# v's first projection moved into the time in which x comes in, with four re-orderings around it

**Profile.** One profiled execution on the slowest core, in us unless ns is written; L12 is line 12 of the kernel. 1 busy time (PEld: TensorE's weight loads), 2 busy tenths in 40 slices (PEclk: granted clock), 3 DMA queues, 4 the chain that ended last, 5 costly groups with the idle time before them and its releaser, 6 DMA issues.

```text
span 396.5 us, 9037 instructions; the slowest of 8 cores (392.3 to 396.5 us)
## 1 busy us (share of the span) xinstructions
PE 360.1 (91%) x3666; PEld 311.0 (78%) x3666; DVE 242.7 (61%) x556; ACT 179.9 (45%) x357; POOL 155.0 (39%) x184
## 2 busy tenths in 40 slices
PE   0889997889999999899999989999799999999992
PEld 0646886668888687687988879899699999999991
DVE  7899897694956948858475653325733333333333
ACT  2874248126446254353533516403544444444443
POOL 8518357561602946700134210000444444444440
PEclk9999999898999989999899999999899999999998
DMA  7931100101910013000034111899979999889001
GB/s 227 319 139 56 53 2 1 55 2 25 340 64 2 2 48 114 0 2 4 2 107 142 72 57 55 238 331 357 288 269 291 323 320 339 309 311 319 26 0 53
DMA packets 13033, 56.13 MB, mean 142 GB/s; under 512 B 1728, under 2 KB 3008, under 8 KB 9920
## 3 DMA queue, kind: packets, MB, share of 16 engines
q1 hardware_dynamic: 12704, 55.40, 41.4%
q10 hardware_dynamic: 288, 0.16, 0.3%
HBM read 55.03 MB, written 0.52 MB: 140 GB/s over the span
## 4 chain that ended last, share of the span: by engine, by line
PE 69%; DVE 11%; DMA 6%; ACT 5%; issue 5%; POOL 3%; SPq 0%; DVEq 0%; POOLq 0%
PE ps L1549 21%; PE ps L1859 18%; PE ps L1453 3%; PE ps L1413 3%; DMA big<-in_w_out 3%; DVE rstd_row L1021 3%; PE ps L1415 3%; PE ps L1414 3%; PE ps L1663 3%; DMA big<-in_xT 2%; PE ps L1560 2%; PE ps L1623 1%; PE ps L1602 1%; PE ps L1633 1%; PE ps L1512 1%
## 5 line engine op out<-in xcount | busy, mean ns | idle before, releaser
L651 POOL TENSOR_TENSOR slab_lo<-ring,slab_hi 128x1024 fp32r<-128x1024 f32 x22 | 51.9, 2358 | 100.8 <-ACT slab_hi L933 100.8
L1859 PEld LDWEIGHTS ps<-kv,ring 128*128 128x128 f32 x672 | 78.6, 191 | 1.9
L1859 PE MATMUL ps<-kv,ring 128*128 128x130 f32 x672 | 78.7, 275 | 0.0
L1378 DVE SCALAR_TENSOR_TENSOR raw<-ps,cols,raw 128x128 f32<-128x128 f32 x84 | 29.4, 351 | 52.9 <-ACT raw L944 51.4
L1549 PE MATMUL ps<-xw_hi,slab_hi 128*128 128x512 f32 (+1 forms) x120 | 49.8, 415 | 0.0
L1549 PE MATMUL ps<-xw_hi,slab_lo 128*128 128x512 f32 (+1 forms) x120 | 48.1, 401 | 0.0
L1549 PE MATMUL ps<-xw_lo,slab_hi 128*128 128x512 f32 (+1 forms) x120 | 48.0, 400 | 0.0
L412 DVE SCALAR_TENSOR_TENSOR kv<-raw,cols,kv 128x1023 f32<-128x1023 f32 (+2 forms) x24 | 34.5, 1438 | 0.3
L944 ACT ACTIVATE raw<-ps,cols 128x128 f32<-128x128 f32 x42 | 19.1, 457 | 33.7 <-PE ps L1859 33.7
L551 POOL TENSOR_TENSOR gam<-gam,beta_m 128x256 f32<-128x256 f32 x16 | 11.2, 733 | 53.9 <-ACT gam L741 53.9
L1549 PE MATMUL ps<-xwn,stage 128*128 128x146 f32 x176 | 29.1, 313 | 0.4 <-DMA stage<-in_w_in 0.4
(11 more groups left out here) (308 smaller groups left out, 730.6 us busy)
## 6 DMA issues: line engine op xcount, KB each, us to landing
ring<-in_w_up SPq DMA_DIRECT2D x22, 1024.0 KB, 7.1
ring<-in_w_down SPq DMA_DIRECT2D x22, 512.0 KB, 8.3
stage<-in_w_in SPq DMA_DIRECT2D x20, 512.0 KB, 3.3
big<-in_xT SPq DMA_DIRECT2D x8, 512.0 KB, 11.9
big<-in_w_out SPq DMA_DIRECT2D x1, 2560.0 KB, 11.3
big<-in_w_out SPq DMA_DIRECT2D x1, 1536.0 KB, 10.4
xwn<-in_xT SPq DMA_DIRECT2D x1, 520.0 KB, 4.8
inverse<-in_final_norm_w SPq DMA_DIRECT2D x1, 512.0 KB, 24.3
```

Source lines behind the costliest of these rows:

```text
L651: pool_.tensor_tensor(down_lo[:, g % 2, :], ring_down(g), down_hi[:, g % 2, :].bitcast(F32), ALU.subtract)\
L1378: dve.scalar_tensor_tensor(y, up[:, LEAD - tap:WIN - tap], cols[:, c + LEAD - tap:c + LEAD - tap + 1], y, ALU.mult, ALU.add)\
L1859: last = pe.matmul(bank(up_bank(g, e))[:, 0:WIN], ring_up(g)[:, e, k, :], h2[:, k, :] if g else x2_w[k], start=(k == 0), stop=(k == KT - 1))
```

**Timings so far.**

| | before |
|---|---|
| time, median of 3 runs | 398.27 us (397.82 to 399.29) |
| the profiled execution | 398.29 us |
| its span, slowest core | 396.5 us (cores: 392.3 to 396.5) |
| TensorE busy | 360.1 us (91%) |
| VectorE busy | 242.7 us (61%) |
| ScalarE busy | 179.9 us (45%) |
| GpSimd busy | 155.0 us (39%) |
| chain that ended last | TensorE 69%, VectorE 11%, DMA 6%, ScalarE 5% |
| TensorE busy from 10 to 20, 20 to 30, 60 to 70 us | 8.58, 8.87, 7.17 of 10 us each |

**Reference program.**

```python
h = rmsnorm(x, norm1_w)
proj = h @ w_in                                   # q, k, v, z, b, a and the pooling columns
qkv = silu(causal_dwconv(proj[..., :1536], conv_w))   # width 4; 4 heads of 128
q, k, v = l2norm(heads(q)) * 128 ** -0.5, l2norm(heads(k)), heads(v)
beta = sigmoid(b);  g = -exp(a_log) * softplus(a + dt_bias)
o = chunk_gated_delta_rule(q, k, v, g, beta)      # a triangular solve per chunk, a chain over chunks
o_a = rmsnorm(o, onorm_w) * silu(z);  o_b = multiscale_pool(...)
x = x + concat([o_a, o_b]) @ w_out
h = rmsnorm(x, norm2_w)
up = causal_dwconv(h @ w_up, ffn_conv_w) + ffn_conv_b   # width 3; D_FF = 2816 = 22 tiles of 128
gate, val = split(up)
y = rmsnorm(x + (silu(gate) * val) @ w_down, final_norm_w)
```

**Patch.**

- The order of slabs becomes k, v, q (it was k, q, v), and both halves of v's first slab are multiplied while x comes in, one tile behind k's: twelve passes for each tile. The filling counts of the startup are set anew, and the product that turns the decays' inputs (`ba_T`) comes after 24 passes rather than 33.
- The first head's preparation runs the decays before the sums of squares of k. VectorE's convolution taps are moved out of the decays' chain, and `scale_columns(0)` comes after `x0(0)`.
- GpSimd makes the right sides of the decays for the later heads in the levels 1 and 6 rather than in level 2.
- MLP: the high parts of the first two w_down tiles are made before the last head's output is evacuated, `h2` is made of `x2_w` in three operations rather than eight, after the first half of the up product, and `tap0(0, 0)` comes before the residual's copy.

```diff
-SLABS = [("k", 0), ("q", 0), ("v", 0), ("k", 1)]
+SLABS = [("k", 0), ("v", 0), ("q", 0), ("k", 1)]
-PREP = ("sumsq_k", "decay", "decay_win", "kk", "sumsq_q")
+PREP_START = ("decay", "sumsq_k", "decay_win", "kk", "sumsq_q")
@@ tensor @@
+            def first_values(k):
+                for half in range(2):
+                    last = split_product(bank(2 + half), slab_hi[:, 1, blk(k)], slab_lo[:, 1, blk(k)],
+                                         xw_hi[:, k, halfc(half)], xw_lo[:, k, halfc(half)], k == 0, k == KT - 1)
+                    if k == KT - 1:
+                        last.then_inc(S["dense_done"], 1)
...
                     first_products(k)
+                    pe.wait_ge(S["slab_lo_done"], 2)
+                    first_values(k - 1)
                 if k % 4 == 3:
                     ba_products(k)
+            first_values(KT - 1)
...
-            at = [INDEX["k", 0, 1] + 1, 0]
+            at = [INDEX["v", 0, 1] + 1, 0]
...
-BA_AT, STARTUP_FIRST = 33, 51
-STARTUP_FILL = {"sumsq_k": 14, "decay": 6, "decay_win": 4, "kk": 6, "sumsq_q": 0}
+BA_AT, STARTUP_FIRST = 24, 30
+STARTUP_FILL = {"decay": 3, "sumsq_k": 4, "decay_win": 2, "kk": 6, "sumsq_q": 0}
@@ gpsimd @@
-            pool_.wait_ge(S["sq_x"], KT)
+            pool_.wait_ge(S["ssum_step"], KT - 1)
...
-                        if step == "level2a":
-                            right_sides(h + 1)
-                            masked_beta(h + 1)
+                        if step == "level1a" and not h:
+                            right_sides(1)
+                            masked_beta(1)
+                        elif step == "level6a" and h + 2 < HEADS:
+                            right_sides(h + 2)
+                        elif step == "level6c" and h + 2 < HEADS:
+                            masked_beta(h + 2)
@@ scalar @@
             norm_o(0)
+            for g in range(2):
+                make_down_hi(g)
             evacuate_o(HEADS - 1)
...
             act.preload_act_table(ACT.Silu)
+            tap0(0, 0)
             act.wait_ge(S["resT_mm"], 1)
             act.activation(res[:, :], bank(4, 2), ACT.Copy).then_inc(S["res_done"], 1)
@@ vector @@
-            evacuate_to(1)
+            evacuate_to(2)
+            conv_taps(dve, 0, "kk", taken)
             dve.wait_ge(S["ba_T_mm"], 1)
...
-            conv_taps(dve, 0, "qqqq", taken)
+            conv_taps(dve, 0, "k", taken)
             evacuate_to(FIRST + 1)
...
-            conv_taps(dve, 0, "vvv", taken)
+            conv_taps(dve, 0, "qqqqvvv", taken)
...
             dve.wait_ge(S["masks_c"], 4 * QUADS)
             x0(0)
+            dve.wait_ge(S["ex_done"], 1)
...
+            scale_columns(0)
...
-            for k in range(KT):
-                dve.scalar_tensor_tensor(h2[:, k, :], x2[:, k, :], cols[:, COL_NORM2 + k:COL_NORM2 + k + 1], rstd2[:, :],
-                                         ALU.mult, ALU.mult).then_inc(S["h2_done"], 1)
             for e in range(2):
+                if e:
+                    for lo, hi in ((0, 4), (4, KT - 1)):
+                        dve.tensor_tensor(h2[:, lo:hi, :], beta_m[:, lo * WIN:hi * WIN].rearrange("p (k t) -> p k t", t=WIN),
+                                          rstd2.unsqueeze(1).to_broadcast([P, hi - lo, WIN]), ALU.mult)\
+                           .then_inc(S["h2_done"], 1)
+                    dve.tensor_tensor(h2[:, KT - 1, :], x2_w[KT - 1], rstd2[:, :], ALU.mult).then_inc(S["h2_done"], 1)
```

More of the change, by code:

```diff
@@ L526, in right_sides @@
                     pool_.wait_ge(S["decay_mm"], h)
+                    pool_.wait_ge(S["decay_win_mm"], h)
                 for part, right, win in ((g_hi[:, :, :].bitcast(F32), right_hi, rwin_hi),
@@ L539, in masked_beta @@
                 if h:
-                    pool_.wait_ge(S["gamb_done"], h)
+                    pool_.wait_ge(S["gamb_done"], 2 * h)
                 for odd in range(2):
@@ L551, in decays @@
                     last = pool_.tensor_tensor(gam[:, c], gam[:, c], beta_m[:, c], ALU.mult)
-                last.then_inc(S["gamb_done"], 1)
+                    if n % 2:
+                        last.then_inc(S["gamb_done"], 1)
                 pool_.wait_ge(S["gwin_exp"], h + 1)
@@ L819, in _ @@
             silu_k(0)
-            silu_q(0)
             act.preload_act_table_set(LN_EXP_SET)
-            for step in PREP:
+            for step in PREP_START:
                 prep(0, step)
@@ L825, in _ @@
                     slabs_to(5)
+                    silu_q(0)
                     silu_v(0)
@@ L884, in _ @@
                         prep(h, "sumsq_q")
-                    elif step in PREP and h + 1 < HEADS:
+                    elif step in PREP_START and h + 1 < HEADS:
                         prep(h + 1, step)
@@ L905, in _, with tap0, make_down_hi @@
             act.wait_ge(S["l_done"], 3 * HEADS)
+            def tap0(g, e):
+                up = bank(up_bank(g, e)) if g else up_first[:, e, :]
+                act.wait_ge(*((S["up_mm"], 2 * g + e + 1) if g else (S["normed2"], e + 2)))
+                if g >= 3:
+                    act.wait_ge(S["act_done"], g - 2)
+                c = COL_FFN_W + (e * FT + g) * FFN_CONV
+                act.activation(up_c[:, g % 3, e, :], up[:, LEAD:WIN], ACT.Identity,
+                               scale=cols[:, c + 2:c + 3], bias=cols[:, COL_FFN_B + e * FT + g:][:, 0:1])\
+                    .then_inc(S["tap0"], 1)
+            def make_down_hi(g):
+                act.wait_ge(down_in[g % RING], 16 * (g // RING + 1))
+                if g >= 2:
+                    act.wait_ge(S["down_mm"], g - 1)
+                else:
+                    act.wait_ge(S["dense_done"], NG)
+                act.activation(down_hi[:, g % 2, :], ring_down(g), ACT.Copy).then_inc(S["down_hi_done"], 1)
             norm_o(0)
+            for g in range(2):
+                make_down_hi(g)
             evacuate_o(HEADS - 1)
@@ L921, in _ @@
             act.preload_act_table(ACT.Silu)
+            tap0(0, 0)
             act.wait_ge(S["resT_mm"], 1)
             act.activation(res[:, :], bank(4, 2), ACT.Copy).then_inc(S["res_done"], 1)
[L925 to L936, removed]
-            for g in range(FT):
[L938 to L946, removed]
+            for g in range(FT):
+                for e in range(2) if g else (1,):
+                    tap0(g, e)
                 act.wait_ge(S["tap_step"], 4 * g + 2)
@@ L952, in _ @@
                 act.activation(act_hi[:, g % 2, :], act_t[:, g % 3, :], ACT.Copy).then_inc(S["act_hi_done"], 1)
-                if g + 1 < FT:
+                if 0 < g < FT - 1:
                     make_down_hi(g + 1)
@@ L1075, in _ @@
             mean_counts()
-            for gp in range(2):
-                dve.reciprocal(inv_cnt[:, gp, :], inv_cnt[:, gp, :]).then_inc(S["cnt_done"], 1)
+            dve.reciprocal(inv_cnt[:, 0, :], inv_cnt[:, 0, :]).then_inc(S["cnt_done"], 1)
             taken = {}
@@ L1086, in _ @@
                .then_inc(S["ba_done"], 1)
-            evacuate_to(2)
             dve.wait_ge(S["ba_done"], 1)
@@ L1091, in _ @@
                .then_inc(S["sc_dve"], 1)
-            conv_taps(dve, 0, "k", taken)
             dve.wait_ge(S["sc_dve"], 1)
@@ L1108, in _ @@
             dve.tensor_scalar(sc[:, 1, :, :], sc[:, 1, :, :], 0.0, None, ALU.max).then_inc(S["sc_dve"], 1)
-            evacuate_to(3)
-            conv_taps(dve, 0, "k", taken)
             dve.wait_ge(S["sc_dve"], 10)
@@ L1156, in prep @@
                 elif step == "kk":
-                    dve.wait_ge(S["gamb_done"], h + 1)
+                    dve.wait_ge(S["gamb_done"], 2 * h + 1)
                     lmat = lmats[h % 2]
@@ L1165, in prep @@
                     dve.wait_ge(S["kk_mm"], 2 * h + 2)
+                    dve.wait_ge(S["gamb_done"], 2 * h + 2)
                     dve.tensor_tensor(gam[:, halfc(1)], bank(PREP_BANKS[1]), gam[:, halfc(1)], ALU.mult)\
@@ L1171, in prep @@
                         scale_columns(h)
[L1173 to L1186, removed]
             def small_rhs(lv):
@@ L1265, in chain @@
                                              ALU.mult, ALU.add).then_inc(S["s_upd"], 1)
+            for step in PREP_START:
+                prep(0, step)
+                evacuate_to(STARTUP_EVAC[step])
+                if step == "decay":
+                    conv_taps(dve, 0, "v", taken)
+                elif step == "decay_win":
+                    for gp in range(1, PG):
+                        dve.reciprocal(inv_cnt[:, gp, :], inv_cnt[:, gp, :]).then_inc(S["cnt_done"], 1)
             dve.wait_ge(S["masks_c"], 4 * QUADS)
             x0(0)
+            dve.wait_ge(S["ex_done"], 1)
+            dve.wait_ge(S["beta_tabs"], 2 + HEADS)
+            dve.tensor_tensor(beg[:, :, :], beta_in[:, :, :], ex[:, 0, :, :], ALU.mult).then_inc(S["sc_dve"], 1)
+            dve.wait_ge(S["sc_dve"], 15)
+            scale_columns(0)
             evacuate_to(PASS_END[0])
@@ L1857, in _ @@
                         if g == 1 and e == 0:
```

(8 more changed lines are left out.)

**Predicted.** The prediction took TensorE to bound the kernel, with the change acting at two places where it waits. Its terms, +4, -4, +0.5 and -1 us, gave 397.8 us, range 394.3 to 401.5.

**After the run.** Slower: a run takes 3.4% more time than it did.

The changed kernel took 412.58 us (median of 4 runs, 410.99 to 414.33). The kernel before, run in turn with it on the same chip, took 398.78 us. The ratio is 1.0339, with a 95% interval of 1.0312 to 1.0367: slower by 3.4%, 13.8 us. Every comparison here leaves out executions in which the cores of one die ran disturbed. The profiled execution took 410.99 us, its span was 409.3 us on core 1 (cores: 400.2 to 409.3, where before had 392.3 to 396.5). TensorE was busy for 369.7 us (360.1 before) and its share of the chain that ended last rose from 69% to 74%.

A forecast was written before the change was run, and what follows sets the result against it.

The forecast's parts named there:

- the startup's loss: Startup: first head's first level starts near 75 instead of 71.01 us, a loss of about 4 us.
- The sum of squares comes 8.4 us later: Startup, TensorE: v's early passes and b and a end near 40.5, so the sum comes 8.4 us after its 32.16.
- A new idle of 4 to 5 us before q: Startup, TensorE: q's group now waits for the first evacuation, 5.3 us after the sum; idle of 4 to 5 us.
- After which the clock will probably be low for some microseconds: Startup, TensorE behind the new idle before q: clock probably low for some microseconds, with no separate term in the sum.
- The right sides start near 56 us and end at 61 to 63, so the decays run 3 to 5 us later: First head's decays: chain about 4 us shorter without convolution taps; right sides end 61 to 63 (55.3 before), decays 3-5 later.
- k's squares behind the decays cost 2.9 us, `scale_columns` gives 2.5 back, the first level starts near 75: First head's preparation: squares cost 2.9 us; split wait on gam and scale_columns behind x0 return 2.5; first level near 75.
- The MLP gains 4 us, the early copies give back up to 1.5: MLP start: removing TensorE's 2.50 us wait and slow passes gains about 4; copies waiting for w_down return up to 1.5.
- Earlier right sides bring 0.5 to 1 us in the heads: Later heads: right sides of the decays made earlier give a gain of 0.5 to 1 us.
- The strongest way to slower: Startup and MLP: idle before q stretches under a low clock to 6 us and the copies block too; 401 us.

**Why the prediction was wrong.**

Forecast were 397.8 us (394.3 to 401.5); measured were 412.6 us against 398.8 for the kernel before.

The main cause: TensorE runs its program in order, and with 48 passes of v put ahead of the sum of squares, that sum came 10.7 us later on the slowest core (42.89 instead of 32.16 us) and 9.2 us later in the mean of the eight. Everything the first head needs hangs on it through rstd: b and a, the decays, the evacuations. That lateness used up the free banks as well, so TensorE stood idle for 4.21 us and then ran at half its clock. With the same 48 passes still early, but the sum ahead of the last 18, and rstd and its first users not stuck behind copies of slabs on ScalarE and VectorE, the kernel took 402.6 us instead of 412.6: 10.0 of the startup's 15.4 us came back. The 15.4 us are 412.6 less the 397.2 us that the kernel took with the MLP's edits alone.

The step that failed is the startup's loss, priced at +4 us in the forecast's addition and measured at about 15. Two terms of it were wrong. The low clock behind the new idle was named and put at nothing. And the way from the sum of squares to the first head's first level was forecast 4 us shorter than before (34.4 us, from 40.6 to 75, where the kernel before needs 38.9), while it came out at 42.2 to 47.6 us. In the means over the cores the first level was 15.6 us later: 9.2 from the sum's own lateness, 6.4 from this way. The single steps:

- *The sum of squares comes 8.4 us later.* It came 9.2 us later in the mean, 10.7 on the slowest core. There the second tile's first pass was 1.1 us later (15.43 instead of 14.29), and 11 passes rather than 7 ran at the slow pace of 0.43 us.
- *A new idle of 4 to 5 us before q.* Right: 4.21 us on every core.
- *After which the clock will probably be low for some microseconds.* Right, but it was given no place in the sum. From 45 to 60 us the granted clock was 0.59 (1.00 before), and what ran then was the chain itself: q's 24 passes took 5.2 us instead of 2.7, the product of `ba_T` 3.4 instead of 1.7. With the idle filled by 18 passes moved from before the sum, and the sum as late as ever, the kernel took 408.4 us, so the idle and the slow stretch right behind it were worth 4.2 us. That is not all of the clock: in that kernel it fell again on five cores, and on the three where it did not reach the sums of squares the first level followed the sum by 39.3 to 39.4 us, nearly the 38.9 of before. Going by these three cores, the 6.4 us of the longer way were the idle and the half clock, but for some 0.4.
- *The right sides start near 56 us and end at 61 to 63, so the decays run 3 to 5 us later.* The last part does not follow: 61 to 63 is 5.7 to 7.7 us later than 55.3. They started at 63.8 and ended at 69.9. Of the 7.8 us between 56 and 63.8, 2.3 are the sum's extra lateness and 4.2 the two stretches at the half clock (2.5 and 1.7); the last 1.3 is unassigned. The gain from taking the convolution's taps out of the chain was real: from the copy of b and a to `g_lo` it took 5.8 us instead of 9.0, so 3.2 of the 4 us claimed.
- *k's squares behind the decays cost 2.9 us, `scale_columns` gives 2.5 back, the first level starts near 75.* From the right sides' end to the first level the kernel before took 15.7 us; with these two terms it would be 16.1, and the first level would start at 77 to 79 by the prediction's own numbers. The forecast allowed 12 to 14; on core 1 it took 19.1. The squares' cost was the clock's: 3.3 us for 16 tiny matmuls on the five cores that were at half of it behind a wait, 1.84 us on the other three. Put back ahead of the decays, they took 1.84 us on all eight, and the kernel 408.7 us, 3.9 less.
- *The MLP gains 4 us, the early copies give back up to 1.5.* With these edits alone the kernel took 397.2 us against 399.2. The wait and the slow passes did go, 2.7 to 4.4 us by core. The last head's output was evacuated 1.2 to 1.8 us later on six cores, behind a copy that waits for w_down.
- *Earlier right sides bring 0.5 to 1 us in the heads.* Not seen, and not measured alone: from the first head's transposed k to the first pass of the up product the median core took 197 us before and after (197 to 200 before, 193 to 200 after).
- *The strongest way to slower*, 401 us, named the right things (a longer idle, a low clock) and priced them at 3 us more.

The error of method was to price a low clock as a remark. The forecast of "idle, then low clock" has to be carried through the chain: the TensorE work behind that idle that was on the path took twice its time, and behind two later waits of 1.0 to 1.6 and some 2.0 us, which all cores had, it had fallen again by k's squares on five of the eight.

The effects are not a sum of independent shares: the filled idle (4.2 us) and the squares (3.9 us) were each measured with all else as in the change, and early rstd, at 10.0 us, removes the idle too. The figures by core come from one profiled execution of each kernel. The 5.4 us that were left with the early rstd were read in traces only: some 4 us of a longer way from the sum at the full clock, up to 3 more on the three cores where the clock fell.

**What to carry to other kernels.**

Filling an idle stretch of an engine with useful work is free only if what the others wait for keeps its place: before work is moved up, look for the first product in that engine's program on which other engines depend, and put the filling behind it. When such a product is moved, follow it through every engine's program, since a copy of a slab ahead of its user held an early sum back by 5.8 us. And where a change makes a new idle on TensorE, price the matmuls behind it at the half clock if they are on the path.

**What the runs showed of the hardware.**

- After the idle of 4.21 us, TensorE ran at the half level (1.2 GHz) for about 12 us on core 1, from 48.98 to 61.1, while busy: through 24 passes of 146 columns, 16 matmuls of 8 columns and nine passes of 512. In the kernel before, an idle of 3.84 us was followed by some 4 us at that level. The Trainium skill, page "TensorE: Matmul & The Clock Gate", section "HAM oscillation — how this bites in real kernels", says that a wait between bursts of matmuls can send the array back to half its clock, so that the next burst starts cold; the trace agrees, with passes 0.43 us apart at 58 us and 0.23 at 62.
- The same program met the same idle with different clocks. In the kernel before, all eight cores took 38.9 us from the sum of squares to the first head's first level; in the changed kernel, with the same new idle of 4.21 us on every core, they took 42.2 to 47.6. With the sum alone moved up, all cores had an idle of 2.08 us: core 1 fell to the half level 0.7 us after it (0.66 granted from 45 to 60 us), while core 3 was granted 0.89 there, and from the sum to the first level it took 54.0 us on the one and 45.2 on the other. In a serial startup such falls were thus worth up to 8.8 us between two cores that run the same program.
- Operations of VectorE and GpSimd took longer side by side. With the product of `ba_T` ahead of v's last passes, a 128x32 operation of VectorE with two inputs took 0.97 us instead of 0.19 while GpSimd multiplied 128x512 tiles, and a right side of GpSimd took 2.02 us instead of 1.04 while VectorE ran its taps; the changed kernel has one such pair too, 0.98 and 2.02 us. The Trainium skill, page "SBUF — State Buffer", section "Who interferes with whom", says that an instruction of VectorE with two inputs in SBUF and one of GpSimd that reads SBUF contend for a shared port, and that the one that comes second is blocked. Both durations fit that: 0.97 is about one whole GpSimd tile of 1.04 us.
